# Modulation groups of a diffusion backbone moved from TensorE to VectorE, in four stages with wider instructions

## The diff under test

Fourteen groups are summed on VectorE. They are placed in four stages: (0, 12) and (0, 13) around the start of v; (1, 8) to (1, 17) from the second output group of up0_0 on; (1, 19) in wout; (1, 23) in the second MLP. In the first two stages a panel is two groups wide, so that an instruction covers 1024 columns and a load of 1 MB has two tiles of 1024 columns. A piece is now one instruction, for one condition. Each stage has its own `raw_d` and `acc`, its first L chunk and its rate of pieces for each L chunk. The patterns of v, wo and the first MLP have twenty M chunks fewer in all.

```diff
@@ -53,17 +53,29 @@
-MODS = ([(0, 0), (0, 4)] + [(0, g) for k in range(3) for g in (k + 1, 5 + k, 8 + k)] + [(0, g) for g in range(11, 24)]
-        + [(1, g) for g in range(14)] + [(1, 23)])
-
-
-MODS_D = [(1, g) for g in range(14, 23)]
-PIECES = 16 * len(MODS_D)
-
-
-def piece_at(i):
-
-    return min(PIECES, 4 * max(i, 0) // 3)
+MODS = ([(0, 0), (0, 4)] + [(0, g) for k in range(3) for g in (k + 1, 5 + k, 8 + k)] + [(0, 11)]
+        + [(0, g) for g in range(14, 24)] + [(1, g) for g in (0, 1, 2, 3, 4, 5, 6, 7, 18, 22, 20, 21)])
+PANEL = 32
+
+
+class OwnSums:
+
+
+    def __init__(self, panels, width, first, rate, before):
+        self.panels, self.width, self.first, self.rate = panels, width, first, rate
+        self.kts = CH_KT // width
+        self.per_chunk = 2 * self.kts
+        self.pieces, self.chunks = PANEL * len(panels), KT // self.kts * len(panels)
+        self.p0, self.d0, self.s0 = before
+
+    def after(self):
+
+        return self.p0 + self.pieces, self.d0 + self.chunks, self.s0 + len(self.panels)
+
+    def behind(self, i):
+
+        at = [self.p0 + min(self.pieces, max(j - self.first, 0) * self.rate[0] // self.rate[1]) for j in (i, i + 1)]
+        return range(*at)
@@ -129,22 +141,22 @@
     quarters = [pat("L" + m, k) for k in range(4) for m in (("MM",) * 4 + ("M",) * 4 if k < 3 else ("M",) * 4 + ("",) * 4)]
     ph.append(Phase("q", "q", quarters, w=wqkv[0], c0=0, operand="HL"))
     mixed, plain = pat("MLMLMLML"), pat("LLLL")
-    ph.append(Phase("v", "v", [mixed] * 4, w=wqkv[0], c0=2 * D, operand="HL"))
-    ph.append(Phase("wo", "res", [mixed] * 4, w=wo[0], operand="HID", layer=0, gate=2 * KT))
-    fewer = [pat("MLMLMLL"), pat("MLLMLL")] * 2
-    fewest = [pat("MLLMLL")] * 2 + [pat("MLLLL")] * 2
+    three, two, single = pat("MLMLMLL"), pat("MLLMLL"), pat("MLLLL")
+    ph.append(Phase("v", "v", [three] * 4, w=wqkv[0], c0=2 * D, operand="HL"))
+    ph.append(Phase("wo", "res", [three] * 4, w=wo[0], operand="HID", layer=0, gate=2 * KT))
+    seven, six = [two, two, two, single], [two, single] * 2
     gap_first = {"up0_0": pat("LMMLMMLL"), "mix": pat("LLMMMMLL"), "up1_0": pat("LLMMMMLL")}
+    first_mlp = {"up0_0": [gap_first["up0_0"]] + [mixed] * 3, "down0_0": seven, "up0_1": seven, "down0_1": seven,
+                 "up0_2": seven, "down0_2": six, "up0_3": six, "down0_3": [plain] * 4}
     for layer in range(2):
         if layer == 1:
             ph.append(Phase("mix", "mix", [gap_first["mix"]] + [plain] * (len(MIX) - 1), w=w_in[0], c0=0, operand="HL"))
             ph.append(Phase("wout", "res", [pat("L" * 8)] * 4, w=w_out[0], operand="YY", layer=1, gate=2 * KT))
         for quarter in range(N_QUARTERS):
-            if quarter == 0:
-                groups = [gap_first[f"up{layer}_0"]] + (fewer[:3] if layer == 0 else [plain] * 3)
-            else:
-                groups = [plain] * 4 if layer else fewer if quarter < 3 else fewest
-            ph.append(Phase(f"up{layer}_{quarter}", "w1", groups, w=w1[layer], c0=quarter * D, operand="HL"))
-            ph.append(Phase(f"down{layer}_{quarter}", "res", fewer if layer == 0 and quarter < 3 else [plain] * 4,
+            up, down = f"up{layer}_{quarter}", f"down{layer}_{quarter}"
+            second = [gap_first["up1_0"] if quarter == 0 else plain] + [plain] * 3
+            ph.append(Phase(up, "w1", second if layer else first_mlp[up], w=w1[layer], c0=quarter * D, operand="HL"))
+            ph.append(Phase(down, "res", [plain] * 4 if layer else first_mlp[down],
                             w=w2[layer], k0=quarter * KT, operand="HID", layer=layer, gate=5 * KT))
     t = g = 0
     for p in ph:
@@ -191,16 +203,29 @@
         return 4 * nth[T] + 4 if by_block(*where[T]) else 4 * nth[T] + 2 * (u + 1)
-    DL = nth[by_name["up0_0"].t0[1] + by_name["up0_0"].l_at(1)[0]]
-    D0 = DL + 3
+    def l_number(name, chunks):
+
+        p = by_name[name]
+        return nth[p.t0[0] + p.l_at(0)[0]] + chunks
+
+    own = []
+    for panels, width, first, rate in (
+            ([(0, 12)], 2, l_number("v", -3), (2, 1)),
+            ([(1, g) for g in range(8, 18, 2)], 2, l_number("up0_0", 7), (3, 2)),
+            ([(1, 19)], 1, l_number("wout", 9), (5, 2)),
+            ([(1, 23)], 1, l_number("up1_0", 7), (3, 2))):
+        own.append(OwnSums(panels, width, first, rate, own[-1].after() if own else (0, 0, 0)))
+    panels = [(o, j) for o in own for j in range(len(o.panels))]
     def pieces_behind(i):
-        return range(piece_at(i - D0), piece_at(i - D0 + 1)) if i >= D0 else range(0)
-
-    def l_of_piece(k):
-
-        return next(i for i in range(D0, len(l_chunks)) if k in pieces_behind(i))
+        return [n for o in own for n in o.behind(i)]
+
+    def l_of_piece(n):
+
+        return next(i for i in range(len(l_chunks)) if n in pieces_behind(i))
+
+    last_piece_at = [l_of_piece(PANEL * s + PANEL - 1) for s in range(len(panels))]
     place_of, last_in, turn = [], [], 0
@@ -322,16 +347,20 @@
         s_out = [m_rows[:, :].rearrange("p (b n) -> p b n", b=4), sb("s_out1", [P, 4, P])[:, :, :]]
         b_tok = flip
         ssq = rbc
-        raw_d = sb("raw_d", [P, 2, CH_KT * CH_N], offset=at_R + 16384)
-        acc = sb("acc", [P, 2, 2, CH_N], offset=at_R + 40960)
+        raw_d, acc = [], []
+        for o, at_raw, at_acc in ((own[0], at_HID, at_HID + 16384), (own[1], at_R + 16384, at_R + 32768),
+                                  (own[2], at_R, at_R + 32768), (own[3], at_R + 16384, at_R + 32768)):
+            n = o.width * CH_N
+            raw_d.append(sb(f"raw_d{len(raw_d)}", [P, 2, o.kts, n], offset=at_raw))
+            acc.append(sb(f"acc{len(acc)}", [P, min(2, len(o.panels)), 2, n], offset=at_acc))
         y_tok = sb("y_tok", [P, 2, D], offset=at_R)
         XG = sb("XG", [P, KT, TOK], offset=at_R + 32768)
         r_tok = rbc[:, 0:2]
         bank = [ctx.enter_context(nc.psum_tensor(f"bank{i}", [P, 512], F32)) for i in range(8)]
-        DCOL = bank[5][:, 0:8]
-        STAT, MCOL, MROW = bank[5], bank[6], (bank[7], bank[4])
+        DCOL = bank[5][:, 0:16]
+        STAT, MCOL, MROW = bank[5], bank[6], (bank[4], bank[7])
         RALL = bank[5][:, TOK:2 * TOK]
         ac_dram = nc.dram_tensor("ac_scratch", (P, TOK), F32, kind="Internal").ap()
@@ -455,9 +484,11 @@
             d_loads = {}
-            for d in range(4 * len(MODS_D)):
-                at = DL + 1 if d < 2 else l_of_piece(4 * (d - 2) + 3) + 3
-                d_loads.setdefault(at, []).append(d)
+            for o in own:
+                for j in range(o.chunks):
+                    at = o.first - 2 if j < 2 else l_of_piece(o.p0 + o.per_chunk * (j - 1) - 1) + 3
+                    d_loads.setdefault(at, []).append((o, j))
+            d_room = [(oper, 5), (oper, 29), (y_op, SSM_GROUPS), (oper, 45)]
             for T in range(N_CHUNKS):
                 p, rep, c = where[T]
@@ -472,15 +503,18 @@
                 dst = raw[:, T % RAW_SLOTS, 0:CH_KT * n].rearrange("p (t n) -> p t n", t=CH_KT)
                 sp.dma_start(dst, chunk_source(ins, p, rep, typ, q, nth[T])).then_inc(raw_in[T % RAW_SLOTS], 16)
                 if typ == "L" and nth[T] in d_loads:
-                    for d in d_loads[nth[T]]:
-                        if d < 2:
-                            sp.wait_ge(oper, 29)
+                    for o, j in d_loads[nth[T]]:
+                        i, d = own.index(o), o.d0 + j
+                        if j < 2:
+                            room, value = d_room[i]
+                            sp.wait_ge(room, value)
                         else:
-                            sp.wait_ge(d_step, 4 * (d - 1))
-                        layer, g = MODS_D[d // 4]
+                            sp.wait_ge(d_step, o.p0 + o.per_chunk * (j - 1))
+                        layer, g = o.panels[j // (KT // o.kts)]
+                        kt = o.kts * j % KT
                         view = ins["mod_w"][layer].rearrange("(t p) n -> p t n", p=P)
-                        src = view[:, 4 * (d % 4):4 * (d % 4) + 4, bass.ds(g * CH_N, CH_N)]
-                        sp.dma_start(raw_d[:, d % 2, :].rearrange("p (t n) -> p t n", t=CH_KT), src).then_inc(d_in[d % 2], 16)
+                        src = view[:, kt:kt + o.kts, bass.ds(g * CH_N, o.width * CH_N)]
+                        sp.dma_start(raw_d[i][:, j % 2, :, :], src).then_inc(d_in[d % 2], 16)
                 h = rep - SCAN0
                 if p.kind == "mix" and h >= 0:
                     if c == 0 and h % 2:
@@ -998,9 +1032,9 @@
                     low_half(T, u)
                 for d in pieces_behind(k):
                     sum_piece(d)
-                for gd in range(len(MODS_D)):
-                    if k == l_of_piece(16 * gd + 15) + 4:
-                        own_bias(gd)
+                for m in range(len(panels)):
+                    if k == last_piece_at[m] + 4:
+                        own_bias(m)
             def low_half(T, u):
@@ -1013,27 +1047,28 @@
             def sum_piece(n):
```

(59 more changed lines are left out.)

## The program it belongs to

```python
for i in range(DEPTH):                                  # 2 layers
    mp = ada_mod(c_ctx[None, :], mod_w[i], mod_b[i])    # shift, scale, gate, shift, scale, gate
    ms = ada_mod(c, mod_w[i], mod_b[i])
    hp = modulate(rms_norm(xp, norm_mix[i]), mp[0], mp[1])
    hs = modulate(rms_norm(xs, norm_mix[i]), ms[0], ms[1])
    ...                                                 # attention (i == 0) or Mamba-2 scan (i == 1)
    xp = xp + mp[2] * op
    xs = xs + ms[2] * os_
    hp = modulate(rms_norm(xp, norm_mlp[i]), mp[3], mp[4])
    hs = modulate(rms_norm(xs, norm_mlp[i]), ms[3], ms[4])
    xp = xp + mp[5] * (jnp.square(jax.nn.relu(hp @ mlp_w1[i])) @ mlp_w2[i])
    xs = xs + ms[5] * (jnp.square(jax.nn.relu(hs @ mlp_w1[i])) @ mlp_w2[i])
```

## Where the time went without the edit

| | before |
|---|---|
| median of 3 runs | 2843.18 us (2841.96 to 2844.39) |
| profiled execution | 2841.19 us, span 2839.4 us |
| TensorE matmuls busy | 2786.6 us, 98% |
| VectorE busy | 1953.1 us, 69% |
| ScalarE busy | 1413.6 us, 50% |
| moved by DMA | 697.71 MB, 246 GB/s on average |
| strips on TensorE (L1631) | 166.6 us busy |
| pieces on VectorE (L1027) | 270 instructions, 190.5 us busy |

### One profiled run, no edit

How to read it: one execution, slowest core, us unless ns; L and a number is a source line. 1 busy time by engine, 2 the same in 40 slices (tenths; PEclk the granted TensorE clock), 3 DMA queues, 4 the chain that set the end, 5 groups by cost and what they waited for, 6 DMA issues and landing times.

```text
span 2839.4 us, 41390 instructions
## 1 busy us (share of the span) xinstructions
PE 2786.6 (98%) x16875; PEld 2305.6 (81%) x16875; DVE 1953.1 (69%) x2857; ACT 1413.6 (50%) x2168; POOL 72.7 (3%) x85
## 2 busy tenths in 40 slices
PE   7999999999999999999999999999999999999998
PEld 4777787777777777788788888888878888888887
DVE  4677464677788787786678777777566666566665
ACT  3554353633333333344667777785464444444444
POOL 0000000000000000000000001120000000000000
PEclk9999999999999999999999999999999999999999
DMA  9998848888888988885677767755565565655653
GB/s 368 358 344 276 308 179 297 304 282 318 315 308 325 325 306 311 297 302 178 207 219 221 230 201 237 224 185 187 185 223 188 183 192 188 190 187 192 184 188 118
DMA packets 379308, 697.71 MB, mean 246 GB/s; under 512 B 12224, under 2 KB 55648, under 8 KB 378352
## 3 DMA queue, kind: packets, MB, share of 16 engines
q1 hardware_dynamic: 374432, 678.47, 70.2%
q0 software_dynamic: 4080, 14.37, 1.6%
q10 hardware_dynamic: 608, 2.23, 0.2%
HBM read 686.50 MB, written 8.52 MB: 245 GB/s over the span
## 4 chain that ended last, share of the span: by engine, by line
PE 91%; ACT 3%; DMA 3%; DVE 3%; issue 0%; ACTq 0%; SPq 0%; DVEq 0%
PE bank L1568 55%; PE bank L1567 13%; PE bank L1570 13%; PE bank L1631 5%; DMA raw<-in_mlp_w 1%; PE bank L1916 1%; ACT SQ L722 1%; DMA raw<-in_mod_w 1%; ACT w_hi L614 1%; DVE w_lo L1011 1%; PE bank L1614 1%; PE bank L1648 1%; PE bank L1934 1%; DMA x_tok<-in_x_sample 0%; PE bank L1931 0%
## 5 line engine op out<-in xcount | busy, mean ns | idle before, releaser
L1011 DVE TENSOR_TENSOR w_lo<-raw,w_hi 128x1024 fp32r<-128x1024 f32 x860 | 1022.7, 1220 | 641.7 <-ACT w_hi L614 640.8
L1568 PE MATMUL bank<-HL,w_hi 128*128 128x512 f32 x4272 | 1386.7, 400 | 11.6 <-DVE HL L1217 6.3
L614 ACT ACTIVATE w_hi<-raw 128x1024 fp32r<-128x1024 f32 x860 | 872.4, 1048 | 910.3 <-PE bank L1568 546.7
L1568 PE MATMUL bank<-HID,w_hi 128*128 128x512 f32 x2560 | 822.0, 398 | 1.2 <-DVE U L1146 1.1
L1568 PEld LDWEIGHTS bank<-HL,w_hi 128*128 128x128 f32 x4272 | 665.0, 189 | 79.1 <-issue 70.7
L1567 PE MATMUL bank<-HL,w_lo 128*128 128x256 f32 x2136 | 595.9, 279 | 0.0
L1570 PE MATMUL bank<-HL,w_lo 128*128 128x256 f32 x2136 | 594.3, 278 | 0.0
L1567 PEld LDWEIGHTS bank<-HL,w_lo 128*128 128x128 f32 x2136 | 402.1, 188 | 97.9
L1570 PEld LDWEIGHTS bank<-HL,w_lo 128*128 128x128 f32 x2136 | 403.1, 189 | 85.5
L1568 PEld LDWEIGHTS bank<-HID,w_hi 128*128 128x128 f32 x2560 | 395.4, 189 | 37.4 <-issue 36.0
L1567 PE MATMUL bank<-HID,w_lo 128*128 128x256 f32 x1280 | 356.4, 278 | 0.0
(11 more groups left out here) (240 smaller groups left out, 1463.0 us busy)
## 6 DMA issues: line engine op xcount, KB each, us to landing
raw<-in_mlp_w SPq DMA_DIRECT2D x256, 1024.0 KB, 5.5
raw<-in_mod_w SPq DMA_DIRECT2D x156, 1024.0 KB, 7.0
raw<-in_ssm_w_in SPq DMA_DIRECT2D x80, 1024.0 KB, 5.5
raw<-in_na_wqkv SPq DMA_DIRECT2D x48, 1024.0 KB, 7.3
raw_d<-in_mod_w SPq DMA_DIRECT2D x36, 1024.0 KB, 9.2
raw<-in_ssm_w_out SPq DMA_DIRECT2D x32, 1024.0 KB, 5.0
raw<-in_na_wo SPq DMA_DIRECT2D x16, 1024.0 KB, 7.3
bc_prompt<-ac_scratch SPq DMA_DIRECT2D x16, 512.0 KB, 7.9
```

Source lines behind the costliest of these rows:

```text
L614: nc.scalar.activation(HI[place_of[k]][:, u * n:(u + 1) * n], raw[:, T % RAW_SLOTS, u * n:(u + 1) * n], ACT.Copy).then_inc(hi_ready, 1)
L1011: nc.vector.tensor_tensor(LO[place_of[k]][:, s], raw[:, T % RAW_SLOTS, s], HI[place_of[k]][:, s], ALU.subtract).then_inc(lo_ready, 1)
L1568: i = nc.tensor.matmul(bank[b][:, :], hi, a, start=first, stop=last)
```

## Measured

Run time went up by 0.57%.

| | before | after |
|---|---|---|
| median | 2843.23 us, 4 runs (2841.96 to 2844.39) | 2858.48 us, 4 runs (2853.84 to 2861.69) |
| ratio, 95% interval | | 1.0057 [1.0045, 1.0069] |
| profiled execution | 2841.19 us, span 2839.4 us | 2861.69 us, span 2859.9 us |
| granted clock, mean of the span | 0.995 | 0.987 |

The changed kernel is 15.3 us slower by the medians. The profiled execution was the slowest of the four, so its trace holds some 3 us more than the median.

The account below looks back on a forecast made before the run. TensorE was taken to bound the kernel wherever the change acts. Savings of 12.8 to 16 us, less 3 to 5 us of waits, gave about -11 us: 2832 us, range 2825 to 2840 us.

Parts of the forecast that it names:

- What a moved group saves on TensorE: Strips and transposes of 4.36 us give way to column products of 1.81 us; five groups save 12.8 us.
- The column products of a double-wide panel: On TensorE, each group summed on VectorE was priced at sixteen small column products, 1.81 us, with no clock term.
- The first stage, around the tail of q: Last three q chunks: two wide pieces each, 2.45 us more; TensorE waits 2 to 4 us, plus 1 us at DMA peaks.
- The reasoning behind that size: Tail of q: VectorE already busy 37.51 of 50 us, and each of the last three chunks gets 2.45 us more.
- The wide pieces in the first MLP: First MLP: a 1225 ns piece replaces 1494 ns, so ten groups fit where nine were, without more VectorE time per chunk.
- The slower way that the forecast named: Loads in v and up0_0 with pieces in the q tail starve TensorE some 18 us, giving 2848 us; slower 0.08.

## Looking back

### Why the prediction was wrong

The kernel became 15.3 us slower (2843.23 to 2858.48 us), where 2832 us was forecast. The main cause is that two costs, about 11 us of lowered TensorE clock and about 18 us at the first stage on VectorE, were larger than the saving of about 13 us. Two steps of the forecast failed: it had no term for what a run of 32 small products in place of 16 does to TensorE's clock, and it sized TensorE's waits at the first stage at 2 to 5 us by VectorE's idle share.

**What a moved group saves on TensorE: right.** A moved group spares TensorE its strips and transposes, 4.36 us, and leaves it 16 small products that add up the partitions, one column each, 1.81 us; for five groups the forecast was 12.8 us. The kernel with the first stage undone and the products split runs twelve groups on VectorE in place of nine and took 2834.77 us against 2842.43 us, 2.6 us a group (1.5 to 3.3 by the interval).

**The column products of a double-wide panel: the missing term.** Two groups that are summed together need 32 of these products in one run, and the forecast priced them as twice 16. In the changed kernel each of the six runs of 32 was followed by a fall of the granted clock from 1.00 to 0.50 (2.4 to 1.2 GHz), although TensorE showed no idle time, and four matmuls that take 0.70 us took 1.28 us for about 5 us behind the run at 762 us. Issued as 16 and 16 on either side of a weight chunk, the same products left the clock at 1.00 throughout the first MLP, and the kernel took 2847.86 us, 10.8 us less by the ratios, or 1.8 us a run. Doubling the nine runs in the kernel before, with nothing else changed, cost 33.1 us: 16.3 us for the products and 1.9 us a run beyond them. With the first stage undone, the same split of the five runs left took 12.2 us off (2846.92 to 2834.77 us), 2.4 us a run. The three figures agree within their intervals. In the trace of that kernel with its runs not split, two of the five were not followed by a fall, so a run of 32 lowers the clock often and not always: 18 of the 20 such runs in the traces did, and no run of 16. What decides it is open.

The Trainium skill, page "TensorE: Matmul & The Clock Gate", section "What's actually happening", says that the clock depends on how busy the array has been recently. The falls behind TensorE's waits agree with that; for the falls behind the runs of products the profile's busy time is no guide, with 5.00 of 5.00 us busy and a granted clock of 0.51 at 1175 to 1180 us. Its section "HAM oscillation — how this bites in real kernels" puts the fall down to waits for DMA; here it came in a run without a wait.

**The first stage, around the tail of q: right place, wrong size.** Two of the moved groups are summed from the last three weight chunks of the q phase on and through v. The forecast allowed 2 to 4 us of TensorE waiting in that tail and 1 us for DMA in v and the first MLP. The changed kernel's trace has 13.0 us of waits from 250 us to the end of v, against 0.3 us before. Undoing the first stage gave 12 us back although two groups, 2 x 2.55 = 5.1 us, returned to TensorE. With the products split the stage cost 2847.86 - 2834.77 = 13.1 us net, 18.2 us gross. The waits in that kernel are 13.1 us; the clock behind them, below its full level in seven windows of 5 us that lack 8.5 us of full clock, part of it in the waits themselves, can carry the rest (an estimate from these windows). Cutting nearly all of the stage's pieces to 64 columns, with every load kept, took 10.8 us away, so most of it is VectorE's work. The rest goes with the stage's loads and the few pieces left, which no run separates; a weight load still kept ScalarE waiting for 3.44 us in that kernel.

**The reasoning behind that size: wrong.** It took VectorE's 37.51 busy us of 50 as room for a quarter more. But ScalarE's copies and VectorE's steps alternate for each chunk, and that cycle, 5.98 us from split to split, was already a little longer than TensorE's 32 matmuls for a chunk, 5.6 us at 0.70 us for four. Two pieces, 2.4 us together, lengthened it to 8.16 us. The idle time between VectorE's steps was time for which it waited on ScalarE, and a piece placed behind `w_lo` does not fit into it. In v too, where the forecast saw the loads as the danger, the waits fell with the pieces, from 5.8 to 1.1 us. The DMA share of 0.97 that it gave for v is that of 200 to 250 us, in the q phase; in v, from 300 to 350 us, the kernel before has 0.85.

**The wide pieces in the first MLP: nearly right.** They took 1279 ns, not 1225, so two pieces of 747 ns were replaced at a saving of 215 ns where 269 were forecast. The 1225 ns came from an instruction that multiplies by a constant; a piece multiplies by a value of its own in each partition. One wait of 3.77 us at 674 us, at a group's end, with 5 us of lower clock behind it, was not foreseen; with the first stage undone a wait of 2.57 us stands at the same place, at 662 us. By the sums it is small, and its cause was not isolated.

**The sum.** -12.8 us for the groups, +10.8 us for the clock behind the runs, +18.2 us for the first stage give +16.2 us, and 15.3 us were measured. The last two terms are differences of measured times, so what the sum tests is the saving of 2.55 us a group alone. The slower way that the forecast named, loads and pieces in the tail of q costing 18 us, was of the right size by luck: it saw a shortage of weights in v and the first MLP, and the runs show the pieces. It would have given 2848 us, and the clock made the rest. A chance of 0.77 was put on faster because both costs were priced by the busy time of instructions.

### What to carry to other kernels

Very small matmuls in a row can lower TensorE's clock while the profile shows the engine busy, so put them between large ones: here no run of 16 was followed by it and 18 of 20 runs of 32 were. Look at the granted clock in short windows behind every such run before widening it. Before adding work to an engine with idle time, follow one cycle of what it exchanges with its neighbours: idle time inside a closed cycle is not room.

### What the runs showed that was not expected

- A run of 32 one-column products, busy throughout, brought the clock from 2.4 to 1.2 GHz in 18 of 20 cases; 16, even right behind eight strip matmuls, never did.
- The ten executions of the kernel with five runs of 32 and no first stage spread over 6.5 us (2842.28 to 2848.75 us, mean clock 0.993 and 0.988 at the ends), the ten with these runs split over 2.4 us (2833.41 to 2835.81 us). That would fit a fall that comes in one execution and not in another; it is not shown, as only one trace of each was kept.
- Waits of TensorE were followed by the same fall: in the kernel with all products split and summed as before, behind a wait of 4.48 us at 257 us the windows from 255 to 265 us have 0.67 and 0.65 of the full clock. They lack (0.33 + 0.35) x 5 = 3.4 us of full clock, part of it in the wait itself, so a wait can cost more than its length.
- The two penalties nearly add up: 10.8 and 12.2 us one by one, 23.7 us together (2858.48 to 2834.77), although one of the six runs is counted in both.
